# Sample attention: the output products over the new keys contract over 128 rows with cleared values in place of 32 rows

**Profile.** The page is one execution under the profiler, slowest core; times in us unless marked ns, Lnnn a source line. Parts: engine busy times, 40 slices in busy tenths (PEclk is TensorE's granted clock), DMA queues, the critical chain, the costliest instruction groups (busy, mean ns, idle before and its releaser), DMA issues. The chain is left out here.

```text
span 2949.2 us, 47650 instructions
## 1 busy us (share of the span) xinstructions
PE 2795.4 (95%) x19305; PEld 2655.9 (90%) x19305; DVE 1330.0 (45%) x2421; ACT 983.9 (33%) x1994; POOL 132.8 (5%) x104
## 2 busy tenths in 40 slices
PE   6999888899999999999999997889999999999997
PEld 5999777798999999999979986778989999999997
DVE  3236766616433333333461477665173333333335
ACT  4215755625222112211242266555251122111222
POOL 0000011101000000000010001111010000000000
PEclk8999999999999999999999999999999999999999
DMA  8200032132211111111323002221221111111121
GB/s 301 72 33 32 30 116 87 55 110 77 81 58 43 57 57 57 48 66 57 113 70 102 22 13 87 87 75 58 88 88 58 44 43 57 43 43 43 43 86 61
DMA packets 139500, 203.25 MB, mean 69 GB/s; under 512 B 8416, under 2 KB 94480, under 8 KB 138832
## 3 DMA queue, kind: packets, MB, share of 16 engines
q1 hardware_dynamic: 139360, 201.27, 19.9%
HBM read 170.45 MB, written 31.00 MB: 68 GB/s over the span
## 5 line engine op out<-in xcount | busy, mean ns | idle before, releaser
L1680 PE MATMUL ps<-hh,wh 128*128 128x352 f32 x2112 | 696.1, 330 | 14.8 <-DVE wl L1168 11.0
L1682 PE MATMUL ps<-hh,wl 128*128 128x352 f32 x2112 | 685.2, 324 | 0.0
L1681 PE MATMUL ps<-hl,wh 128*128 128x352 f32 x2112 | 683.5, 324 | 0.0
L1680 PE MATMUL ps<-uh,wh 128*128 128x352 f32 x1536 | 500.2, 326 | 4.1 <-DVE modn L1632 2.6
L1681 PE MATMUL ps<-ul,wh 128*128 128x352 f32 x1536 | 493.0, 321 | 0.0
L1682 PE MATMUL ps<-uh,wl 128*128 128x352 f32 x1536 | 493.0, 321 | 0.0
L1680 PEld LDWEIGHTS ps<-hh,wh 128*128 128x128 f32 x2112 | 401.4, 190 | 20.9 <-DVE wl L1168 11.0
L1681 PEld LDWEIGHTS ps<-hl,wh 128*128 128x128 f32 x2112 | 402.5, 191 | 1.3
L1682 PEld LDWEIGHTS ps<-hh,wl 128*128 128x128 f32 x2112 | 401.6, 190 | 0.0
L640 ACT ACTIVATE wh<-raw 128x2048 fp32r<-128x2048 f32 (+1 forms) x86 | 164.3, 1911 | 580.0 <-PE ps L2101 579.0
L1645 DVE TENSOR_TENSOR y<-ps,y 128x352 f32<-128x352 f32 x336 | 173.1, 523 | 351.5 <-PE ps L1682 351.2
(11 more groups left out here) (286 smaller groups left out, 4093.9 us busy)
## 6 DMA issues: line engine op xcount, KB each, us to landing
ada_v<-w_ada SPq DMA_DIRECT2D x32, 1024.0 KB, 6.3
raw<-w_up SPq DMA_DIRECT2D x32, 1024.0 KB, 5.3
raw<-w_down SPq DMA_DIRECT2D x32, 1024.0 KB, 5.0
raw<-w_in SPq DMA_DIRECT2D x12, 1024.0 KB, 6.9
x_kept<-xr SPq DMA_DIRECT2D x6, 1408.0 KB, 9.4
xf<-x_kept SPq DMA_DIRECT2D x2, 4224.0 KB, 13.3
x_kept<-xf SPq DMA_DIRECT2D x6, 1408.0 KB, 5.8
xr<-x_kept SPq DMA_DIRECT2D x2, 4224.0 KB, 13.6
```

The source lines that it names most:

```text
L1680: pe.matmul(out, w_hi, m_hi, start=start and k == 0, stop=False)
L1681: pe.matmul(out, w_hi, m_lo, start=False, stop=False)
L1682: return pe.matmul(out, w_lo, m_hi, start=False, stop=stop and k == nk - 1)
```

**Old kernel.**

- time, median of 3 runs: 2948.57 us (2943.88 to 2949.45)
- the profiled execution's own time: 2950.99 us
- its span: 2949.2 us
- TensorE matmul busy (PE): 2795.4 us, 95%
- TensorE weight load busy (PEld): 2655.9 us, 90%
- VectorE (DVE) / ScalarE (ACT) / GpSimd (POOL) busy: 1330.0 / 983.9 / 132.8 us
- mean granted TensorE clock: 0.977 of full speed

**Reference program.**

```python
# A: swa_sample, kk = 128 cached + 32 new keys        B: fox_sample, kk = 256 cached + 32 new keys
s = jnp.einsum('bqhgd,bkhd->bhgqk', qg, kk) * SCALE
p = sink_softmax(s, sink)                # B: softmax(s + F_q - F_k, causal), F = cumsum(log f)
o = jnp.einsum('bhgqk,bkhd->bqhgd', p, vv)
# then: concatenate(oA, oB) @ w_out, RMSNorm, gate, residual, MLP
```

**Change tried.** The last block of the output products is contracted over all 128 rows of the transposed probabilities. For that, rows 0 to 95 of the value operand have to be zero: `vs_new` is cleared there once at the start, ScalarE's copy into it writes rows 96 to 127 only, and GpSimd clears rows 0 to 95 of the tail tile of `vf` in each layer, behind the evictions that fill that tile. A counter (`az_ok`) has one more step per layer; waits on it are renumbered.

```diff
         def _(pool):
+            pool.memset(vs_new[0:NEWP, :], 0.0)
             pool.memset(zerob[:, :], 0.0).then_inc(sm("zero_ok"), 1)
...
+                pool.wait_ge(sm("zero_ok"), 3)
+                pool.wait_ge(sm("ev_act"), l * n_act(NPJ) + n_act(q_of(1, TT) + 1))
+                pool.memset(vf[0:NEWP, TT, :], 0.0).then_inc(sm("az_ok"), 1)
+                pool.wait_ge(sm("az_ok"), 3 * l + 1)
                 pool.wait_ge(sm("og_lo"), 2 * (l + 1))
...
-                        pool.wait_ge(sm("az_ok"), 2 * l + 1)
+                        pool.wait_ge(sm("az_ok"), 3 * l + 2)
...
-                copy(vs_new[:, :], vs[:, TT, :]).then_inc(sm("new_kept"), 1)
+                copy(vs_new[NEWP:P, :], vs[NEWP:P, TT, :]).then_inc(sm("new_kept"), 1)
...
-                act.wait_ge(sm("az_ok"), 2 * (l + 1))
+                act.wait_ge(sm("az_ok"), 3 * (l + 1))
...
-                dve.wait_ge(sm("az_ok"), 2 * (l + 1))
+                dve.wait_ge(sm("az_ok"), 3 * (l + 1))
...
-                            ins = pe.matmul(out, vs_new[NEWP:P, 64 * w:64 * w + 64], pt[NEWP:P, 1, pc], start=False, stop=True)
+                            ins = pe.matmul(out, vs_new[:, 64 * w:64 * w + 64], pt[:, 1, pc], start=False, stop=True)
...
-                            ins = pe.matmul(out, vf[NEWP:P, TT, h * HD:(h + 1) * HD], pt[NEWP:P, 2, pc], start=False, stop=True)
+                            ins = pe.matmul(out, vf[:, TT, h * HD:(h + 1) * HD], pt[:, 2, pc], start=False, stop=True)
```

**Predicted.** The prediction took TensorE, running matmuls without a gap, as the bound. Direct effects summed to zero to +0.5 us and the clock falls were expected to stay, perhaps one shortening by a microsecond or two: 2948 us, range 2938 to 2952.

**Effect.** New time over old: 0.9938, so faster.

The changed kernel takes 2929.67 us (2928.07 to 2929.84), against 2948.35 us for the kernel before: 0.62% faster, ratio 0.9938 with a 95% interval of 0.9921 to 0.9955. That is 18.7 us. The two profiled spans are 2949.2 and 2928.1 us, 21.1 us apart, and the mean granted clock rises from 0.977 to 0.983.

What follows compares the result with a forecast made beforehand.

Steps and rivals of the forecast that it cites:

- TensorE is the limit: Around the output products, matmuls follow without a gap, so only a change in how long TensorE's instructions hold it moves the end.
- The clears: Two clears on GpSimd, each some half microsecond, fit its idle wait until 357.81 us; nothing moves onto the path.
- The step that failed first: Output products on TensorE: 128 rows take the same time as 32, at most 0.01 us more each, 0.3 us over 32.
- the falls: TensorE's clock drops to 1.2 GHz behind the small products, costing about 5 us a layer, 10 us in all.
- That doubt: 128-row products beside them are just as short, so the clock falls stay; perhaps one of four shortens by a microsecond or two.
- Its strongest case: All four clock falls on TensorE vanish: about 2938.5 us, 0.35% faster; chance 0.22 for faster by over 0.2%.
- the sum: Direct effects of the change, with nothing else moving onto the path: zero to +0.5 us, clock apart.

**Why the prediction was wrong.**

The prediction was 2948 us with a range of 2938 to 2952 and a chance of 0.71 for a change within 0.2%; the changed kernel took 2929.67 us against 2948.35, 0.62% faster. The main cause: before, products of 128 rows and of 32 rows alternated on TensorE, each change between the two made it wait and kept the products of two heads from running at the same time, and the clock fell to 1.2 GHz behind both stretches. With one form throughout, none of this happens. Putting the products of one form next to each other, with 32 rows kept, brought 16.8 of the 18.7 us.

**What was right.** TensorE is the limit there, so a change in its pace moves the end one for one: 9.9 us were gained in each layer near the products and hardly any of it was lost again. The clears cost nothing that could be measured: with the clears in place but the products at 32 rows the kernel took 2948.16 us against 2948.15, with an interval of 0.1% either way.

**The step that failed first.** The prediction read that a 32-row and a 128-row product each hold TensorE for 0.23 us, and concluded that products over 128 rows throughout would take the same time. But 0.23 us was the price of the alternation, which both neighbours paid. With 128 rows throughout, four records of products pass in 0.12 us where two took 0.23; the first stretch of products and transposes went from 5.39 to 1.99 us and the second, of products alone, from 4.60 to 1.66 (in layer 0). Two runs show that it is the order and not the row count. With 32 rows kept, but the four 32-row products of a group put behind its 128-row ones, the kernel took 2931.40 us, 16.8 us of the 18.7 that the change gained, with stretches of 2.20 and 1.91 us. With 64 rows in the same alternating order it took 2946.30 us, no change within its interval, at the same 0.23 us. No run separates the row count from the row at which the smaller product starts.

The 0.23 us has two parts. Two records of one product start 0.08 us apart, and the next product, in the other form, started 0.15 us behind them. Without a change of form the records of one head follow each other at 0.06 us, so that a product of two takes 0.12, and the products of two heads, whose sums go to different halves of the output partitions, run at the same time, so that it comes to 0.06 each. Of the 0.17 us saved on a product of the first stretch about 0.11 is then waiting and 0.06 the overlap, an estimate from these spacings.

This agrees with the Trainium skill, TensorEngine Tiling (Array Packing), Key Properties: changing the tiling mode drains TensorE, while moving to another tile of the same mode does not. Here a change of form took 0.15 us from one start to the next, against 0.06 without one, while heads that write different halves of the output partitions follow each other without that wait. The same page of the Trainium skill, section Performance Considerations, recommends row tiling for contractions of up to 64 rows; in alternation with 128-row products of 32 columns, both 32 and 64 rows were slower here than 128.

**The page before had the hint.** In its own timeline two 32-column records took 0.23 us, while one record of the projection, with 352 columns, took 0.16 (from one start to the next in the row of matmuls ahead of the products: 608.69 to 608.85). More than five times the columns in less time says that it was not the columns that held the engine, and a neighbour with the same shape should have been looked for that does not alternate. The same trace had one: in the second stretch each head has two 128-row products in a row, and their four records took 0.35 us (620.44 to 620.79), only 0.12 more than the two records of a product that stands alone.

**The clock.** The prediction saw the falls and put giving them all back at 10 us, but doubted that they would go, because the 128-row products are just as short and would still be there. That doubt failed with the first step: those products were slow only because of their neighbours. With the two forms grouped, the same 32-row products left the granted clock at 1.00; with 64 rows in alternation it fell to 0.50 again behind three of the four stretches. So alternation does not bring the fall every time: in the traces of the three kernels that alternate it came behind 11 of 12 stretches, in the two that do not behind none of 8. The one that was spared, the second stretch of layer 0 with 64 rows, kept its pace; why no fall came there is open.

The clock's share is read from the traces. In layer 0, the products of the first group of heads (609.10 to 610.93 us) ran wholly at 2.4 GHz before and shrank by 1.23 us (1.83 to 0.60); the transposes and the second group's products behind them, which ran mostly at 1.2 GHz, shrank by 2.17 (610.93 to 614.49, against 608.94 to 610.33), of which 0.94 is then the clock's if the products lose as much to the changes of form as the first group's. The second stretch ran at 2.4 GHz and shrank by 2.94. That makes 1.23 + 1.23 + 2.94 = 5.4 us for the changes of form, and for the clock 0.94, plus 1.96 between the stretches (5.95 to 3.99), plus 1.58 behind the second, up to a small matmul further on: 4.5 us. The last term agrees with the stretch that was spared the fall: from its end to the same matmul 19.19 us passed, 1.57 less than the 20.76 before. Over both layers that is about 11 and 9 us, an estimate of about 20 beside the 18.7 measured and the 21.1 between the two profiled spans.

**The other side.** Its strongest case, all four falls gone at 2938.5 us, had the clock's part nearly right (9 us by the trace for the 10 forecast) and lacked the 11 us of the changes of form, for which the sum had zero to plus 0.5.

**What to carry to other kernels.**

Where TensorE is the limit, short matmuls of different row counts should not alternate: put those of one form next to each other, or fill the small contraction up to the form of its neighbours with cleared values. Here contracting over 128 rows, 96 of them cleared, brought 18.7 us and regrouping alone 16.8, without a clear; by their intervals the two cannot be told apart. Only products of 32 columns were run. A price read from a stretch holds for that order; before carrying it to a changed order, look at how the same shape runs where its neighbours are like itself.

**What the runs showed of the hardware.**

TensorE's clock fell from 2.4 to 1.2 GHz behind stretches in which the profile shows PE busy without a gap: before the change, the windows from 609 to 613 us have 4.00 of 4.00 us busy and a clock of 0.87, and the next four microseconds run at 0.50. This came behind 11 of 12 stretches in which the forms alternate and behind none of 8 in which they do not.

```profile
609.00:613.00 4.00, 4.00 (x32) 3.14 (x31) 0.00 (x0) 0.96 (x2) 0.00 (x0) 0.87 0.00 0
613.00:617.00 4.00, 4.00 (x18) 3.81 (x19) 0.00 (x0) 0.49 (x1) 0.00 (x0) 0.50 0.00 0
```

A wait at a change of form counts as busy time of the matmul records, whose ends are modelled. What shows it is the spacing of the starts: 0.23 us for two records of 32 columns in alternation, and 0.35 us for eight in a row.

Products of one form that write different halves of the output partitions ran at the same time: with 128 rows throughout, the first records of two heads start 0.013 us apart, and four records pass in 0.12 us, though those of one head follow each other at 0.06 us.
